# Memory projections first with the load of x beside them, and three smaller edits, in a hybrid decoder step on one core

### What is the reference?

```
memory K, V of both layers = mem_prompt (256 x 1024) @ w_xa_k[l], w_xa_v[l]      # 4 products, also outputs
for l in 0, 1:
    x += mixer_l(rmsnorm(x))       # l = 0: pooling and gated convolution; l = 1: SSD scan with 4 groups of heads
    x += cross_attention(rmsnorm(x), memory K, V)
y = rmsnorm(x)
```

### Which lines change?

Four things are changed.

- **Memory first.** The memory stage follows the memory's rows at once. x is loaded on SP's queue between weight units; after every even memory unit TensorE does one *side job*: turning one piece of x into free banks of acc[0], or spreading the first scales, or turning the old states. ScalarE squares x from x_in and sums with the accumulator; VectorE copies the turned piece to x. The first root and scales follow after the last piece, and 11 of the 16 steps of the first norm (eight scalings and eight subtractions) run from unit 20 on.
- **First even units.** Units 32 and 33 are split by ScalarE and VectorE as the memory's are; TensorE runs four single units instead of a pair and two. The pooling weights are loaded after the last memory tile has been turned.
- **Reciprocal between taps.** In groups 0 to 2 it runs after tap 1 of the next group's taps.
- **Norm 3.** The first matmul of the token sums raises w_used for the last buffer (the next unit's first matmul then doesn't), and the pair keeps three late k-tiles, not two.

The semaphore sums_t_ready goes; sums_stored counts its step.

```diff
@@ SP
-            with sp.Fori(0, TT // 2) as m:
-                for i in range(2):
-                    sp.wait_ge(result, 2 * m + i + 2)
-                    sp.dma_start(x_in[:, i, :], ...).then_inc(x_loaded[i], 16)
...
+            def x_load(i):
+                if i < 2:
+                    sp.wait_ge(result, i + 2)
+                else:
+                    sp.wait_ge(tile_turned, i - 1)
+                    sp.wait_ge(sq1_ready, i - 1)
+                if i < TT:
+                    sp.dma_start(x_in[:, i % 2, :], ins["x_prompt"][0, i * P:(i + 1) * P, :]).then_inc(x_loaded[i % 2], 16)
...
+            for u, (l, j, i) in enumerate(MEMORY):
+                columns(ins["w_xa_v" if j else "w_xa_k"][l], i * P)
+                if u == 1:
+                    x_load(0)
+                    x_load(1)
+                elif u % 2 and u // 2 < TT:
+                    x_load(u // 2 + 1)
...
                 if first:
-                    sp.wait_ge(h32_ready, 1)
+                    sp.wait_ge(kv_turned, len(MEMORY))
@@ GpSimd
             def pool_group(g, first):
-                split(2)
+                if first:
+                    t.unit()
+                    t.unit()
+                else:
+                    split(2)
@@ TensorE
             def take(extra=None):
                 s, n = t.unit()
                 pe.wait_ge(w_split[s], n)
-                marks = [w_used[1 - s]] + ([extra] if extra is not None else [])
+                marks = ([] if given[0] else [w_used[1 - s]]) + ([extra] if extra is not None else [])
+                given[0] = False
...
-            def token_sums(src, into):
+            def token_sums(src, into, give=False):
                 for i in range(TT + 1):
                     rows = P if i < TT else NB
                     ins = pe.matmul(into[0:rows, i:i + 1], src[:, i * P:i * P + rows], one, start=True, stop=True)
+                    if give and i == 0:
+                        ins.then_inc(w_used[1 - t.turn], 1)
+                        given[0] = True
...
-                token_sums(sum_late, M0)
+                token_sums(sum_late, M0, give=n_th == 3)
...
-                for k in range(1, KT - 2):
+                late = (KT - 3, KT - 2, KT - 1)
+                for k in range(1, KT - 3):
...
+            def side_job(n):
+                pe.wait_ge(tile_moved, n)
+                if n <= TT:
+                    rows = P if n < TT else NB
+                    pe.wait_ge(x_loaded[n % 2], 16 * (n // 2 + 2))
+                    for k in range(KT):
+                        ins = pe.transpose(turned_in[:, k * P:k * P + rows], x_in[0:rows, n % 2, k * P:(k + 1) * P], ident[0:rows, 0:rows])
+                elif n == SPREAD:
+                    pe.wait_ge(rstd_ready, 1)
...
+                ins.then_inc(tile_turned, 1)
...
+            for u in range(len(MEMORY)):
+                memory_tile(u % 2)
+                if u:
+                    memory_rows((u - 1) % 2, u)
+                if u % 2 == 0 and u // 2 <= CONV_ROWS:
+                    side_job(u // 2)
+            memory_rows(1, len(MEMORY))
...
-            project_pair((0, 1), pw_used, 0)
-            project(0)
-            project(1)
+            project(0, pw_used, 0)
+            for a in (1, 0, 1):
+                project(a)
@@ ScalarE
+            def square(i):
+                rows = P if i < TT else NB
+                act.wait_ge(x_loaded[i % 2], 16 * (i // 2 + 2))
+                if i:
+                    act.wait_ge(sq1_ready, i)
+                act.activation(sq[0:rows, 0, 0:D], x_in[0:rows, i % 2, :], ACT.Square, accum_out=ssq[0:rows, i:i + 1]).then_inc(sq1_ready, 1)
...
+            for u, (l, j, i) in enumerate(MEMORY):
+                s = u % 2
+                a, r, _ = t.next(s)
+                act.wait_ge(result, r)
...
+                copy(kt_out[:, s, :], acc[a][:, 0:NM], moved[a])
...
+                hi_half(s, u // 2 + 2)
...
+                if u % 2 == 0 and u // 2 <= TT:
+                    square(u // 2)
+                if u // 2 == TT and u % 2 == 0:
+                    first_root()
+                if u == 2 * SPREAD:
+                    first_scales()
+                for n, at in enumerate(H_UNITS):
+                    if at + 2 == u and H_OPS[n][0] == "scale":
+                        hi_of(H_OPS[n][1])
@@ VectorE
+            for u, (l, j, i) in enumerate(MEMORY):
+                s = u % 2
+                lo_of(s, u // 2 + 1)
+                if l and i == 0:
+                    dve.wait_ge(kv_stored[j], 16)
+                natural(l, j, i // 2, s, u + 1)
+                if u % 2 and u // 2 + 1 <= CONV_ROWS and u // 2 + 1 != SPREAD:
+                    side_out(u // 2 + 1)
+                if u == 2 * TT:
+                    scales(1)
+                if u in H_UNITS:
+                    first_norm(*H_OPS[H_UNITS.index(u)])
...
                 for k in (1, 2, 3):
+                    if k == 2 and between is not None:
+                        between()
...
-                if not last:
-                    taps_of(1, bc[:, 0, :], 28, 1, 0, 4, 17 + g, 0)
-                scales(g + 4)
+                if last:
+                    scales(g + 4)
+                else:
+                    taps_of(1, bc[:, 0, :], 28, 1, 0, 4, 17 + g, 0, between=lambda: scales(g + 4))
```

More of the change, by code:

```diff
@@ L508, in build @@
         added_at = {2: 0, 3: 7, 4: 28, 5: 35}
+        MEMORY = [(l, j, i) for l in range(2) for j in range(2) for i in range(KT)]
+        SPREAD, POOL_ROWS, CONV_ROWS = TT + 1, TT + 2, TT + 3
+        H_OPS = [("scale", 0)] + [op for j in range(1, KT) for op in (("scale", j), ("low", j - 1))] + [("low", KT - 1)]
+        H_UNITS = [20, 22, 23, 24, 25, 26, 27, 28, 29, 30, 31]
+        turned_in = acc[0][:, 512:1536]
+        spread_rest = acc[1][:, 512:512 + NB]
         block = ctx.enter_context(nc.Block())
@@ L548, in _ @@
                 sp.dma_start(x_in[:, i, :], ins["mem_prompt"][0, i * P:(i + 1) * P, :]).then_inc(x_loaded[i], 16)
-            with sp.Fori(0, TT // 2) as m:
-                for i in range(2):
-                    sp.wait_ge(result, 2 * m + i + 2)
[L552 to L568, removed]
+            def x_load(i):
[7 more added lines that the diff above has]
+                else:
+                    sp.dma_start(x_in[0:NB, 0, :], ins["x_sample"].rearrange("b s d -> (b s) d")).then_inc(x_loaded[0], 16)
+            for u, (l, j, i) in enumerate(MEMORY):
[5 more added lines that the diff above has]
+                    x_load(u // 2 + 1)
             def cross(l):
@@ L1236, in _ @@
             ins.then_inc(sums_turned, 1)
-            pe.wait_ge(sums_t_ready, 1)
+            pe.wait_ge(sums_stored, 1)
             for k in range(2):
@@ L1420, in hi_half, with hi_of @@
                 copy(w_hi[:, s, :], w_raw[:, s, :], mw_hi_done)
-            def memory_pair(row, i, first, keys, n, last=False):
-                for s in range(2):
-                    a, r, _ = t.next(s)
-                    act.wait_ge(result, r)
-                    if not first:
-                        act.wait_ge(kt_stored[s], row)
-                    copy(kt_out[:, s, :], acc[a][:, 0:NM], moved[a])
-                    if keys is not None:
-                        act.wait_ge(moved[a], t.taken[a] + 1)
-                        act.dma_start(keys[ds(2 * i + s, 1)].rearrange("a p m -> (a p) m"), kt_out[:, s, :]).then_inc(kt_stored[s], 16)
-                    if not last:
-                        hi_half(s, n + 2)
+            def hi_of(j):
+                act.wait_ge(h32_ready, j + 1)
+                copy(h_hi[:, j, :], h32[:, j % 2, :], hi_ready)
@@ L1454, in hi_halves @@
+            for n, (op, j) in enumerate(H_OPS):
+                if op == "scale" and (n >= len(H_UNITS) or H_UNITS[n] + 2 >= len(MEMORY)):
+                    hi_of(j)
             def hi_halves(base):
@@ L1901, in _ @@
             step(dve.memset(sd[:, :], 1.0))
-            for i, s in enumerate((moved[0], moved[1], kv_nat, cv_ready, tapped, st_read, st_stored[0], st_stored[1], s_stored)):
+            for i, s in enumerate((moved[0], moved[1], kv_nat, cv_ready, tapped, st_read, st_stored[0], st_stored[1], s_stored, summed)):
                 dve.memset(credit[:, i:i + 1], 0.0).then_inc(s, 1)
@@ L2295, in gather, with taps_of @@
                 step(dve.tensor_copy(g_st[:, state:state + n, :], st_sc[:, ds(src, n), :]))
-            def taps_of(a, dst, taps, n_tiles, i, state, keep, n):
+            def taps_of(a, dst, taps, n_tiles, i, state, keep, n, between=None):
                 t.next(a)
```

146 lines of the change are left out of this document (61 added, 85 removed).

### What did one profiled run look like?

One profiled execution on the slowest core, in us unless ns is written; L12 is line 12 of the kernel. 1 busy time (PEld: TensorE's weight loads), 2 busy tenths in 40 slices (PEclk: granted clock), 3 DMA queues, 4 the chain that ended last, 5 costly groups with the idle time before them and its releaser, 6 DMA issues. The chain is left out here.

```text
span 2542.1 us, 37838 instructions
## 1 busy us (share of the span) xinstructions
PE 2348.9 (92%) x15139; PEld 2225.0 (88%) x15139; DVE 1313.8 (52%) x2106; ACT 604.4 (24%) x966; POOL 664.6 (26%) x588
## 2 busy tenths in 40 slices
PE   5989999999999988999799999999999997989996
PEld 5879999999999987898689799879979985978985
DVE  4463444323231354555747764774687476535555
ACT  2431111000000023222322321330232033332223
POOL 0012233232323322222113422332342332321220
PEclk9989999999999999999889999999999998999998
DMA  4663232222222224444222423332332332244432
GB/s 143 197 192 112 93 102 87 83 92 96 93 92 91 91 83 142 148 153 158 80 86 84 118 79 106 108 92 87 94 113 87 114 97 70 97 154 148 158 113 97
DMA packets 288351, 281.55 MB, mean 111 GB/s; under 512 B 10666, under 2 KB 251980, under 8 KB 287151
## 3 DMA queue, kind: packets, MB, share of 16 engines
q1 hardware_dynamic: 197592, 124.87, 16.8%
q0 software_dynamic: 24912, 85.47, 9.3%
q10 hardware_dynamic: 65711, 69.32, 8.4%
HBM read 173.48 MB, written 23.73 MB: 78 GB/s over the span
## 5 line engine op out<-in xcount | busy, mean ns | idle before, releaser
L822 PE MATMUL acc<-h_hi,w_hi 128*128 128x344 f32 x2232 | 491.7, 329 | 31.0 <-POOL w_lo L681 16.8
L681 POOL TENSOR_TENSOR w_lo<-w_raw,w_hi 128x1024 fp32r<-128x1024 f32 x153 | 389.8, 2548 | 432.5 <-DMA w_hi<-w_raw 432.5
L822 PE MATMUL acc<-h_lo,w_hi 128*128 128x344 f32 x2232 | 477.0, 322 | 0.0
L822 PE MATMUL acc<-h_hi,w_lo 128*128 128x344 f32 x2232 | 474.6, 321 | 0.0
L822 PEld LDWEIGHTS acc<-h_hi,w_hi 128*128 128x128 f32 x2232 | 378.4, 190 | 43.4 <-issue 24.9
L822 PEld LDWEIGHTS acc<-h_lo,w_hi 128*128 128x128 f32 x2232 | 380.8, 191 | 0.0
L822 PEld LDWEIGHTS acc<-h_hi,w_lo 128*128 128x128 f32 x2232 | 375.8, 189 | 0.0
L677 POOL TENSOR_TENSOR zero<-zero 128x1 f32<-128x1 f32 x173 | 44.7, 258 | 1146.2 <-issue 682.6
L1978 DVE TENSOR_TENSOR x<-acc,x 128x1032 f32<-128x1032 f32 x96 | 118.2, 1232 | 255.7 <-PE acc L847 255.7
L1021 PE MATMUL acc<-y_hi,w_hi 128*128 128x344 f32 x384 | 129.1, 336 | 11.6 <-DVE x L2163 7.3
L1021 PE MATMUL acc<-y_hi,w_lo 128*128 128x344 f32 x384 | 124.3, 324 | 0.0
(11 more groups left out here) (309 smaller groups left out, 4234.1 us busy)
## 6 DMA issues: line engine op xcount, KB each, us to landing
w_hi<-w_raw POOLq DMA_DIRECT2D x153, 512.0 KB, 2.9
w_raw<-in_w_in_even SPq DMA_DIRECT2D x48, 512.0 KB, 3.7
w_raw<-in_w_in_odd SPq DMA_DIRECT2D x41, 512.0 KB, 3.7
cache<-in_cache_mem_k ACTq DMA_DIRECT2D x8, 2048.0 KB, 8.5
cache<-in_cache_mem_v ACTq DMA_DIRECT2D x8, 2048.0 KB, 8.1
w_raw<-in_w_xa_k SPq DMA_DIRECT2D x16, 512.0 KB, 4.3
w_raw<-in_w_xa_v SPq DMA_DIRECT2D x16, 512.0 KB, 4.0
w_raw<-in_w_out_even SPq DMA_DIRECT2D x16, 512.0 KB, 3.7
```

The source lines that it names most:

```text
L681: pool.tensor_tensor(lo, raw_ap, hi.bitcast(F32), ALU.subtract).then_inc(done, 1)
L822: ins = pe.matmul(acc[a][:, n * 512:n * 512 + CH], wt[:, s, w], mv[:, k, n * CH:(n + 1) * CH], start=(k == 0 and j == 0), stop=(k == KT - ...
```

### What were the times without the change?

| | us |
|---|---|
| median of 3 runs | 2544.62 (2541.22 to 2547.41) |
| the profiled execution | 2543.95 |
| its span, first to last instruction | 2542.1 |
| TensorE busy | 2348.9 (92%) |
| VectorE, GpSimd, ScalarE busy | 1313.8, 664.6, 604.4 |

### What was expected?

TensorE works 2348.9 of 2542.1 us, so only idle or slow stretches can be won. 2543.95 - 38.0 + 14 - 19.7 - 7.3 - 10.8 = 2482.2, with 0.67 for the median 2483 us; own range 2470 to 2497, stated range 2463 to 2509.

### Did it help?

Faster: a run takes 2.5% less time than it did.

| | median us | runs | ratio to before, 95% interval |
|---|---|---|---|
| before | 2546.01 | 2541.22 to 2549.81, 4 runs | |
| changed | 2481.32 | 2478.16 to 2486.37, 4 runs | 0.9749 [0.9724, 0.9774] |

The forecast was 2483. The profiled execution of the changed kernel is the slowest of its four (2486.37 us, span 2484.5), so stretches are compared profile with profile, and several later runs of the same code show how far one execution may be off.

The account below looks back on a forecast made before the run.

Parts of the forecast that it names:

- Memory first, -38.0: Kernel start: with x moved away, the first memory matmul starts near 19.7 us instead of 57.69, -38.0 us.
- x work inside the memory stage, +14: Memory stage: side jobs, x loads and norm steps lengthen it by 14 us, bounds +6 and +36.
- The DMA term: Memory stage: 512 KB of x delays the even weights 1.5 us a pair, 9 us over six pairs.
- The norm steps: Memory stage: first-norm steps on VectorE delay the last twelve units' low halves by 0.25 us each, 3 us.
- First norm and first even units, -19.7: Behind the memory stage: first norm and four even units take 46.4 us instead of 66.1, -19.7; without cover -12.
- the cover: First even units: ScalarE and VectorE split units 32 and 33, h_lo of five tiles ready; without it -12, not -19.7.
- Norm 3, -7.3: Norm 3: second unit's 4.13 us wait goes, 1.6 of the third's 3.25 remain; -7.3 us, bounds -4 and -9.5.
- Reciprocal, -10.8: Ends of three SSD groups: earlier reciprocal removes the spread's 4.44 us wait, 3.6 us a group, -10.8; bounds 0 and -16.5.
- The hold that the prediction puts onto the norm tiles: SSD group ends: GpSimd's next split moves onto VectorE's norm tiles, so 2 us are paid there; 3.6 stands, not 5.5.
- Later stages shifted whole: Later stages: taken as shifted whole, change 0; their growth was named as a sign that the prediction is wrong.
- heavy: Rival, memory stage: x loads delay weights a whole landing, norm steps unhidden, +36 instead of +14: 2505 us; chance 0.18.
- no clock was lost: Slower rival, memory stage: TensorE gaps in each pair lower the granted clock, 2576 us; chance 0.04.

Follow-up runs that it names:

- run 1: Changed kernel with each x load of the memory stage issued behind the next even unit's weights, not ahead of them: 2476.21 us, ratio 0.9733.
- run 2: Changed kernel with the x loads of tiles 2 to 8 issued on ScalarE's DMA queue instead of SP's: 2481.76 us, ratio 0.9753.
- run 3: Changed kernel loading only 64 of 1024 columns of x tiles 2 to 7, output not the reference's: 2477.29 us, one run.
- run 8: Changed kernel with only 5 of the first norm's 16 steps in the memory stage, not 11: 2487.77 us, ratio 0.9786.
- run 7: Changed kernel with the first two even units' weights split by GpSimd, as before the change: 2483.36 us, ratio 0.9773.
- run 6: Changed kernel without the norm 3 edit (weights given back by the next projection, two late tiles): 2486.97 us, ratio 0.9780.
- run 5: Changed kernel with the reciprocal of the SSD groups put back behind the taps: 2488.72 us, ratio 0.9789.
- run 12: Run 1's kernel with GpSimd forming each w_lo in four passes of 256 columns: 2465.29 us, ratio 0.9690.
- run 9: Run 1's kernel with GpSimd forming each w_lo in two passes of 512 columns, not one of 1024: 2470.50 us, ratio 0.9704.

### Why was the prediction right, point by point?

- *Memory first, -38.0:* -37.6; the last memory row and one w_lo pass do set the start.
- *x work inside the memory stage, +14:* +10.1 in the profiled execution and +6.3 to +8.5 in three others, near the bound of +6. The mechanism stood (runs 1 to 3: bytes in front of the even weights; TensorE, at 7.06 us a pair, would not have waited), two terms of the sum were too large. The DMA term, 1.5 us a pair, was 0.9 to 1.2 (7.57 to 7.85 against 6.66): 5.5 to 7 us for 9, of which 2.4 us TensorE would have needed for itself. The norm steps, 3 us, were nothing that can be read (run 8; from unit 20's copy to the last one, where the steps run, both kernels take 36.0 us).
- *First norm and first even units, -19.7:* -19.5. Run 7 prices one piece of the cover, the split by ScalarE and VectorE, at 3.8 us; run 8 the steps inside the stage at 8.7.
- *Norm 3, -7.3:* the third unit was reached 7.1 us earlier against the pair's start (26.2 for 33.3 us). The step that failed is what lies around it, which the prediction takes "as shifted whole". Behind it TensorE reaches dta before VectorE has it (2.29 us for 1.51; 1.5 to 3.7 in the eight executions with the whole edit). Ahead of it the token sums, root and scaling took 1.5 us longer in this execution, the sums at a granted clock of 0.50 where it was 0.78; run 6, which lacks the edit, has the same 1.5, and runs 1, 3 and 8 lack it, so this part isn't the edit's price. Net 4 against the kernel before, 6 against run 6.
- *Reciprocal, -10.8:* the profiled execution has -10.7, but the working held in one group of three, and the sum's closeness is in part luck. In group 1 the long tap was held as before (3.29 us), t_sum came 3.4 us earlier against the token sums (the working has 3.3), TensorE waited 2.5 us for o_lo, and the group became 4.0 us shorter (the working has 3.6; its rows give 3.9, 1507.5 less 1503.6). In groups 0 and 2 the tap took 1.28 instead of 3.42 us and t_sum came 5.1 us earlier. The step that failed there is the tap's length, which the sum leaves as it was. It is not the edit that shortened it: run 5 has the short tap in the same two groups. What differs is which instruction comes first: before, tap and pass begin within 0.01 us of each other and the tap is held; in group 0 of the changed kernel the tap begins 0.09 us ahead, and GpSimd's pass is held. The hold that the prediction puts onto the norm tiles isn't there in group 0: that pass, from 1445.07 on, meets a tap (2.24 us), as it did before. With run 5 as the control the edit is worth 7.3 us in this execution and some 8 on the mean of nine.
- *Later stages shifted whole:* they grew, which the prediction names as a sign of being wrong, by 5.7 us in all; it put these losses at nothing. Before norm 3 and behind group 3 the profiled execution lost 1.7 and 2.6 us. In the ten executions with the new memory stage and undivided w_lo passes the first of these stretches is 1008.1 to 1013.7 us (before 1008.8) and the second 396.6 to 401.7 (before 395.7). The token sums of norm 3 wait 3.3 us for VectorE in every run with undivided w_lo passes (before 1.68): GpSimd forms a w_lo from 1195.36 on, and VectorE's last two additions, from 1195.91 on, take 2.78 us; before, the pass begins at 1243.54, behind the first of the two (1242.80), and they take 1.16. With four passes the two stretches are 1006.9 and 393.2 us, both below before's, which fits the holds; that the change itself causes the loss isn't shown, since the kernel before has one profile.
- *Rivals:* the memory stage was neither heavy nor free, no clock was lost there (granted 1.00), and the two small edits came with 15 of the 65 us.

So the mechanisms stood, and the closeness of the number is in part luck. In the profiled execution the sum is 4.2 us off: the memory stage, sized 3.9 too large, covers about half of the losses that weren't foreseen (1.7 in norm 3, 5.7 in the later stages). That execution is the slowest of the four, 5 us over the median, so that 2483 stands 1.7 us from the median.

### What carries over to other kernels?

When a load is put into a queue that already has critical loads, look which of the loads has slack and put it in front of that one; another queue at the same moment does not help. Where one engine's long passes hold another's instructions, the place at which an edit gains is not the place where the hold is paid: price the sum over several groups, not the first one. And cutting a long GpSimd pass into four was worth 11 us here (run 12 against run 1), about as much as moving the reciprocal, although GpSimd's own busy time rose by 139 us.

### What did the runs show of the hardware that was not expected?

Where a VectorE instruction with two inputs in SBUF (the memory of the tiles) meets a GpSimd pass, the one that comes second waits for the end of the first, not for idle time of the other engine. With passes of 1024, 512 and 256 columns (2.5, 1.4 and 0.86 us) the held time was 130, 107 and 60 us and the time 2476, 2470 and 2465 (ratios 0.9733, 0.9704, 0.9690; only the first and the last are clear of each other). Which of the two waits can turn on less than 0.1 us: in the 33 group ends with taps and undivided passes, the long tap took 1.28 us wherever it began 0.07 us or more ahead of the pass (the pass then took 2.4 to 3.5 us), and 3.3 to 3.5 us wherever it began later than that. In the trace of the changed kernel all 52 VectorE additions, products and the like (TENSOR_TENSOR, SCALAR_TENSOR_TENSOR) that begin well inside a w_lo pass (0.05 us behind its start to 0.3 ahead of its end) with their inputs in SBUF are longer than others of their shape, and so are four copies; of the 71 that take one input from TensorE's accumulator (acc) none is, nor is one of the 13 reciprocals and reductions. The Trainium skill ("SBUF — State Buffer", section "Who interferes with whom") says that whoever comes first gets the shared ports for the whole instruction and the other blocks fully; the rows above run 9, those in run 5 and these runs agree.

The same instructions up to the last memory tile took 116.8 to 120.7 us in four executions, and the three SSD groups 656.9 to 667.9 in nine. A few microseconds in one profile are landings and meetings of that execution, and should be read only where several runs agree.
